# Opening of a transformer kernel by contraction halves: first modulation split in two, projection order changed

## The edit

It reorders the opening in four ways, and no load and no product is added.

1. SP loads halves 4 and 5 (scale of features 0 to 511) ahead of 2 and 3, the first unit of column block 0 behind them, then halves 2 and 3, the first unit of block 2, halves 6 and 7, and the second units of both blocks.
2. The modulation of contraction rows 0 to 511 (features 0 to 511) is done first, from modulation blocks 0 and 2; rows 512 to 1023 follow from blocks 1 and 3. `half_cols` and `half_mod` take the place of `mod_cols` and `transposed_mod`. The sums of odd blocks go to PSUM bank 4 instead of 3.
3. PE runs the first unit of column blocks 0 and 2 on the first half of h, then the second units of both (`half_unit`). `first_sums(1)`, `first_direct(1)` and `first_sums(3)` stand between and within these units. `head_sums(0)` comes behind the fourth unit and no longer within the second chunk.
4. `keep_busy` goes from 10 to 14 (each is two matmul instructions), and counters that follow from the new order change by one.

```diff
@@ -443,11 +443,8 @@
             sp.dma_start(xs[:, :, :], xr).then_inc(x_loaded, 16)
             for dst, src in ((ident[:, :], A["k_ident"]), (ones[:, :], A["k_ones"])):
                 sp.dma_start(dst, src).then_inc(small_loaded, 16)
-            for h in range(2, 6):
-                first_ada(h)
-            for h in range(6, 8):
-                sp.wait_ge(ada_used, h - 5)
-                first_ada(h)
+            first_ada(4)
+            first_ada(5)
 
             hsp, lsp = Count(h_split), Count(l_split)
             n = [0]
@@ -551,7 +548,16 @@
                 dn(base + (GRP - 1), 0)
                 n[0] += 1
 
-            for c in (0, 2, 1, 3, 4, 5):
+            columns(A["w_qkv"][0], 0, NC, (0,))
+            first_ada(2)
+            first_ada(3)
+            columns(A["w_qkv"][0], 2 * NC, NC, (0,))
+            for h in (6, 7):
+                sp.wait_ge(ada_used, h - 5)
+                first_ada(h)
+            columns(A["w_qkv"][0], 0, NC, (UK,))
+            columns(A["w_qkv"][0], 2 * NC, NC, (UK,))
+            for c in (1, 3, 4, 5):
                 columns(A["w_qkv"][0], c * NC, NC)
                 if c == 1:
                     for dst, src in ((ntri[:, :], A["k_ntri"]), (mcausal[:, :], A["k_causal"]),
@@ -821,9 +827,29 @@
             act.wait_ge(x_loaded, 16)
             act.wait_ge(dve_step, 2)
             rms_stats(True)
+
+            def half_mod(q):
+
+                scale, shift = mod(0)
+                g = 2 * q + 1
+                act.wait_ge(mod_taken, q + 1)
+                if q == 0:
+                    act.wait_ge(xt_ready, xt.up(4))
+                for j in range(2):
+                    k, b = 2 * g + j, ps[:, 4 + g, j * S:(j + 1) * S]
+                    act.activation(b, b, ACT.Identity, bias=shift[:, k:k + 1], scale=scale[:, k:k + 1]).then_inc(act_step, 1)
+                    step.up()
+                act.wait_ge(v_ready, v.up())
+                act.activation(hh[:, 4 * q:4 * q + 2, :], shifted_parts(q), ACT.Copy).then_inc(hh_ready, 1)
+                hhr.up()
+                act.wait_ge(act_step, step.value())
+                act.activation(hh[:, 2 * g:2 * g + 2, :], bank_k(g), ACT.Copy).then_inc(hh_ready, 1)
+                hhr.up()
+
             ahead(-2)
-            transposed_mod(*mod(0), 1)
+            half_mod(0)
             ahead(0)
+            half_mod(1)
 
             lin = [0]
 
@@ -877,7 +903,7 @@
             def qk_out(c):
 
                 b = 4 * (0, 2, 1, 3)[c]
-                act.wait_ge(unit_used, PLAN["qkv"] + 2 * c + 2)
+                act.wait_ge(unit_used, PLAN["qkv"] + (3 if c == 0 else 2 * c + 2))
                 act.activation(FT[:, b:b + 4, :].rearrange("p k t -> p (k t)"),
                                pair().rearrange("p a b -> p (a b)"), ACT.Copy).then_inc(act_step, 1)
                 act.wait_ge(act_step, step.up())
@@ -898,7 +924,7 @@
                 act.wait_ge(pt_evac, pte.up())
 
             act.preload_act_table_set("natural_log_exp_and_others")
-            ahead(PLAN["qkv"] + 1)
+            ahead(PLAN["qkv"] + 2)
             qk_out(0)
             ahead(PLAN["qkv"] + 3)
             qk_rs()
@@ -948,7 +974,7 @@
                 transposed_mod(*mod(which), taken)
 
             wo("wo0")
-            norm_first(1, 3)
+            norm_first(1, 4)
 
 
             silr, atr, ahr = Count(sil_ready), Count(at_ready), Count(ah_ready)
@@ -1006,7 +1032,7 @@
 
             ffn("ffn0", NFF)
             root_table()
-            norm_first(0, 5)
+            norm_first(0, 6)
             ahead(PLAN["win"])
 
 
@@ -1036,7 +1062,7 @@
             gated_high(1)
             ahead(PLAN["wout"])
             wo("wout")
-            norm_first(1, 7)
+            norm_first(1, 8)
             ffn("ffn1", NFF, True)
             ahead(PLAN["mem"])
             act.wait_ge(x_ready, xrd.up())
@@ -1572,22 +1598,59 @@
                 dve.wait_ge(ada_first[h % 6], 32 if h >= 6 else 16)
                 for k in range(UK):
                     w, s = first_halves[h][:, k, :], scol[:, UK * (h % 2) + k:UK * (h % 2) + k + 1]
-                    if k == 0 and h in (0, 2, 4, 6):
+                    if k == 0 and h % 2 == 0:
                         i = dve.tensor_scalar(acc, w, s, None, ALU.mult)
                     else:
                         i = dve.scalar_tensor_tensor(acc, w, s, acc, ALU.mult, ALU.add)
                     i.then_inc(ada_used if k == UK - 1 else ada_acc, 1)
                     dve.wait_ge(ada_used if k == UK - 1 else ada_acc, (usedd if k == UK - 1 else accd).up())
 
-            for h in (0, 1, 2):
-                first_ada(h)
+            def half_cols(q, bank):
+
+                dve.wait_ge(mod_sums, msum.up())
+                o, o1 = slice(4 * q, 4 * q + 4), slice(8 + 4 * q, 12 + 4 * q)
+                m, b, gain = ps[:, bank, 0:16], cols[:, C_BADA:C_BADA + 16], cols[:, C_NMIX:C_NMIX + 8]
+                dve.tensor_tensor(modB[:, o], m[:, o], b[:, o], ALU.add).then_inc(dve_step, 1)
+                dve.wait_ge(dve_step, step.up())
+                dve.tensor_tensor(modA[:, o], m[:, o1], b[:, o1], ALU.add).then_inc(dve_step, 1)
+                dve.wait_ge(dve_step, step.up())
+                dve.scalar_tensor_tensor(modA[:, o], modA[:, o], 1.0, gain[:, o], ALU.add, ALU.mult).then_inc(mod_taken, 1)
+                dve.wait_ge(mod_taken, mtk.up())
+
+            def half_mod(q, between=None):
+
+                scale, shift = mod(0)
+                g = 2 * q
+                if q == 0:
+                    dve.wait_ge(xt_ready, xt.up(4))
+                for j in range(2):
+                    k = 2 * g + j
+                    i = dve.tensor_scalar(shifted_parts(q)[:, j, :], ps[:, 4 + g, j * S:(j + 1) * S],
+                                          scale[:, k:k + 1], shift[:, k:k + 1], ALU.mult, ALU.add)
+                i.then_inc(v_ready, 1)
+                dve.wait_ge(v_ready, v.up())
+                if between:
+                    between()
+                dve.wait_ge(hh_ready, hhr.up())
+                dve.tensor_tensor(hl[:, 2 * g:2 * g + 2, :], shifted_parts(q), hh[:, 2 * g:2 * g + 2, :].bitcast(F32),
+                                  ALU.subtract).then_inc(h_ready, 1)
+                hr.up()
+                low(g + 1)
+
+            first_ada(0)
+            first_ada(1)
             rms_apply()
-            for h in (4, 5, 6, 7):
-                first_ada(h)
-            ahead(-2)
-            mod_cols(0, 0, 3)
-            transposed_mod(*mod(0))
+            first_ada(4)
+            first_ada(5)
+            half_cols(0, 3)
+            half_mod(0, lambda: ahead(-2))
+            first_ada(2)
+            ahead(-1)
+            first_ada(6)
+            first_ada(7)
             ahead(0)
+            half_cols(1, 4)
+            half_mod(1)
 
 
             rsr, nrm = Count(rs_ready), Count(normed)
@@ -2375,12 +2438,12 @@
 
             def first_cols(c, q, first):
 
-                return ps[:, 3, 4 * c + q:4 * c + q + 1], dict(start=first, stop=False, skip_group_check=True)
+                return ps[:, 4 if c % 2 else 3, 4 * c + q:4 * c + q + 1], dict(start=first, stop=False, skip_group_check=True)
 
             def first_sums(c):
 
                 for q in range(4):
-                    o, flags = first_cols(c, q, c == q == 0)
+                    o, flags = first_cols(c, q, c < 2 and q == 0)
                     i = pe.matmul(o, acc_of(0, c)[:, q * P:(q + 1) * P], ones[:, 0:1], **flags)
                 return i
 
@@ -2394,21 +2457,45 @@
                         i = pe.matmul(o, first_halves[h][:, k, q * P:(q + 1) * P], scol[:, UK + k:UK + k + 1], **flags)
                 return i
 
+            def half_unit(pair, q, blocks, fresh=False):
+
+                if blocks[0] == 0:
+                    pe.wait_ge(l_split, lsp.up())
+                for b in blocks:
+                    o = ps[:, pair + b // 2, (b % 2) * S:(b % 2 + 1) * S]
+                    for k in range(UK):
+                        bank_of_h(fresh and b == 0, k)
+                        cs = slice(b * P, (b + 1) * P)
+                        i = mm3(o, wh[n[0] % SPL][:, k, cs], wl[n[0] % SPL][:, k, cs], hh[:, UK * q + k, :], hl[:, UK * q + k, :],
+                                q == k == 0 and b % 2 == 0, q == 1 and k == UK - 1)
+                if blocks[-1] == UK - 1:
+                    i.then_inc(unit_used, 1)
+                    used.up()
+                    n[0] += 1
+                    lin[0] += q
+
             pe.wait_ge(small_loaded, 32)
             pe.wait_ge(ada_used, usedd.up(2))
             first_sums(0)
-            first_direct(1)
+            pe.wait_ge(xn_ready, xn.up())
+            transposes(tv, range(4))
+            pe.wait_ge(ada_used, usedd.up(2))
+            first_sums(2).then_inc(mod_sums, 1)
+            msum.up()
+            keep_busy(14, 0)
+            pe.wait_ge(mod_taken, mtk.up())
+            half_unit(0, 0, (0, 1, 2, 3), fresh=True)
```

(13 more changed lines are left out.)

## The computation

```python
sc = jax.nn.silu(c)
mod = sc @ w_ada[0] + b_ada[0]                 # 1024 -> 6144
sh_m, sc_m, g_m, sh_f, sc_f, g_f = jnp.split(mod, 6, axis=-1)
h = rms_norm(x, norm_mix[0]) * (1 + sc_m) + sh_m
qkv = h @ w_qkv[0]                             # 1024 -> 3072
# q and k are normed per head, then causal attention, @ w_o, ...
```

## The kernel as it stood

| | us |
|---|---|
| median of 3 timed runs | 1413.97 (1413.55 to 1416.56) |
| profiled execution | 1408.87 |
| its span | 1407.2 |
| first projection matmul in it | 39.02 |
| PE busy | 1336.1 (95%) |
| DVE busy | 1039.1 (74%) |
| ACT busy | 764.9 (54%) |
| POOL busy | 85.3 (6%) |

### One profiled run, no edit

The page is one execution under the profiler, slowest core; times in us unless marked ns, Lnnn a source line. Parts: engine busy times, 40 slices in busy tenths (PEclk is TensorE's granted clock), DMA queues, the critical chain, the costliest instruction groups (busy, mean ns, idle before and its releaser), DMA issues.

```text
span 1407.2 us, 19460 instructions
## 1 busy us (share of the span) xinstructions
PE 1336.1 (95%) x7464; PEld 1148.3 (82%) x7464; DVE 1039.1 (74%) x1078; ACT 764.9 (54%) x780; POOL 85.3 (6%) x81
## 2 busy tenths in 40 slices
PE   5999999999999899999999899999989989999995
PEld 5988788887899788888999788888878968888884
DVE  7887877888777765546476677888886457779996
ACT  2665534333534544433581556777765565777773
POOL 0000000000100000000000104000004000400000
PEclk9999999999999999999999999999999999999998
DMA  9997589997766575555543435999985412699990
GB/s 358 388 322 243 180 283 307 306 312 255 253 226 197 166 249 187 186 182 164 167 141 109 137 109 168 333 351 348 347 277 153 151 60 91 207 328 349 347 352 31
DMA packets 208909, 327.72 MB, mean 233 GB/s; under 512 B 9456, under 2 KB 146352, under 8 KB 208832
## 3 DMA queue, kind: packets, MB, share of 16 engines
q1 hardware_dynamic: 195536, 276.71, 58.3%
q0 software_dynamic: 13296, 49.93, 10.6%
HBM read 325.56 MB, written 1.05 MB: 232 GB/s over the span
## 4 chain that ended last, share of the span: by engine, by line
PE 82%; DVE 11%; ACT 4%; issue 2%; DMA 1%; SPq 0%; DVEq 0%; ACTq 0%
PE ps L2252 24%; PE ps L2254 23%; PE ps L2253 23%; DVE w_low L1433 3%; ACT w_high L702 2%; PE ps L2788 1%; PE ps L3000 1%; DMA small<-in_w_ada 1%; PE ps L2631 1%; DVE features L1578 1%; DVE h_low L2126 1%; PE ps L2363 1%; DVE stats L1970 1%; DVE x_rows L1961 1%; DVE small L1551 1%
## 5 line engine op out<-in xcount | busy, mean ns | idle before, releaser
L1433 DVE TENSOR_TENSOR w_low<-raw,w_high 128x2048 fp32r<-128x2048 f32 x254 | 586.1, 2312 | 241.7 <-ACT w_high L702 239.6
L702 ACT ACTIVATE w_high<-raw 128x2048 fp32r<-128x2048 f32 x254 | 484.2, 1908 | 302.0 <-PE ps L2254 279.5
L2252 PE MATMUL ps<-w_high,h_high 128*128 128x512 f32 (+1 forms) x888 | 349.9, 394 | 8.1 <-DVE h_low L1558 4.0
L2254 PE MATMUL ps<-w_high,h_low 128*128 128x512 f32 (+1 forms) x888 | 343.0, 386 | 0.0
L2253 PE MATMUL ps<-w_low,h_high 128*128 128x512 f32 (+1 forms) x888 | 342.6, 386 | 0.0
L2252 PEld LDWEIGHTS ps<-w_high,h_high 128*128 128x128 f32 x888 | 166.9, 188 | 42.8 <-issue 8.3
L2254 PEld LDWEIGHTS ps<-w_high,h_low 128*128 128x128 f32 x888 | 166.8, 188 | 34.3
L2253 PEld LDWEIGHTS ps<-w_low,h_high 128*128 128x128 f32 x888 | 167.2, 188 | 31.5 <-issue 0.2
L2252 PE MATMUL ps<-h_high,w_high 128*128 128x256 f32 x592 | 173.3, 293 | 6.5 <-DVE h_low L1558 6.5
L2253 PE MATMUL ps<-h_low,w_high 128*128 128x256 f32 x592 | 169.0, 285 | 0.0
L2254 PE MATMUL ps<-h_high,w_low 128*128 128x256 f32 x592 | 168.9, 285 | 0.0
(11 more groups left out here) (376 smaller groups left out, 1463.0 us busy)
## 6 DMA issues: line engine op xcount, KB each, us to landing
raw<-in_w_down SPq DMA_DIRECT2D x124, 512.0 KB, 5.2
raw<-in_w_gate_up SPq DMA_DIRECT2D x88, 512.0 KB, 5.5
scratch<-in_w_ada POOLq DMA_DIRECT2D x40, 1024.0 KB, 5.6
raw<-in_w_gate SPq DMA_DIRECT2D x80, 512.0 KB, 5.0
raw<-in_w_up SPq DMA_DIRECT2D x80, 512.0 KB, 6.3
raw<-in_w_qkv SPq DMA_DIRECT2D x24, 512.0 KB, 16.2
raw<-in_w_o SPq DMA_DIRECT2D x24, 512.0 KB, 4.7
raw<-in_w_in SPq DMA_DIRECT2D x24, 512.0 KB, 5.4
```

What stands on the lines that cost most here:

```text
L702: act.activation(wh[u % SPL][:, :, 0:w], raw[u % RAW][:, :, 0:w], ACT.Copy).then_inc(h_split, 1)
L1433: dve.tensor_tensor(wl[u % SPL][:, :, 0:w], raw[u % RAW][:, :, 0:w], wh[u % SPL][:, :, 0:w].bitcast(F32), ALU.subtract).then_inc(l_split, 1)
L2252: pe.matmul(o, h1, h2, start=start, stop=False, skip_group_check=True)
L2254: return pe.matmul(o, l1, h2, start=False, stop=stop, skip_group_check=True)
```

## Measured

About level: a run takes 0.38% more time than it did.

The changed kernel takes 1418.82 us (median of 5, 1417.02 to 1421.09), the kernel before 1413.58 (median of 5, 1412.12 to 1416.56). The ratio is 1.0038, 95% interval [1.0021, 1.0055]: 5.4 us slower, 3.0 to 7.8. The forecast was +3.1 us, 1417.1, with a range up to 1419.8. The profiled execution has a span of 1415.3 us (before: 1407.2). The forecast's own range of 1415.5 to 1418.5 missed it by 0.3 us, the wide one held it.

A forecast was written before the change was run, and what follows sets the result against it. PE seemed the bound from 39 us, with DVE only 0.6 us ahead at the first scores; later DVE work (+1.4) and one clock fall (+1.7) give +3.1 on 1413.97, so 1417.1 us, range 1412.0 to 1419.8.

The forecast's parts named there:

- Loads and first half: Opening: reordered loads arrive in 2.7 us steps; first modulation half's columns end at 25.2, low parts at 29.9 us.
- Filler: keep_busy(14) ahead of PE's first unit: 28 matmuls from 24.6 to 30.2 us, bounds 29.5 and 31.0.
- Work moved onto PE: Sums and first_direct(1) now between PE's units: 5.4 us of the 8.8 gained given back at full clock, leaving 3.4 lead.
- DVE's stream: DVE waits for PE's second sums, so ada(0,4) starts 2.0 us later, PE stands 4.5, first scores +1.4 us.
- The landing: POOL's loads for ada(0,5): issued 2.0 us later, landing as long after issue as before (9.6 and 10.5 us).
- The clock: PE's clock falls once, behind the one-column matmuls or the gap before the scores: +1.7 us; one-fall forecast has chance 0.38.
- rival 2: Both falls of PE's clock, at the one-column matmuls and the gap: +4.8 us, 1418.8; chance 0.25.
- Rival 1: No gate by DVE, PE's lead of 3.4 us survives: −3.4 us (1410.6) in full, −1.2 (1412.8) in part; chance 0.22.
- the working of PE alone: PE's four units and head_sums(0), without waiting for DVE, end at 60.8 us against 64.2 before: a 3.4 us lead.
- The span: Whole kernel: the 5.1 us between profiled execution and median of timed runs was taken as the same for both kernels.

The follow-up runs named there:

- fill: Changed kernel with 32 filler matmuls on PE in its gap ahead of the first attention scores; 1417.93 us, ratio 1.0029 to the kernel before.
- a_norm: Changed kernel with DVE's masks, units 6 and 7 and qk_norm(1) ahead of ada(0,5), later ada halves moved back; 1415.14 us, ratio 1.0012 to the kernel before.
- the second profile: The changed kernel itself, equal code, run once more; 1421.62 us, ratio 1.0057 to the kernel before.
- late: Kernel before the change with one more DVE instruction of 2.3 us ahead of ada(0,4); 1416.11 us, ratio 1.0018 to the kernel before.
- interleave: Changed kernel with first_direct(1) cut into four parts spread over PE's first unit, first_sums(1) behind them; 1418.33 us, ratio 1.0040 to the kernel before.
- both: Changed kernel with the edits of interleave and fill together; 1414.80 us, ratio 1.0003 to the kernel before.
- no_direct: Changed kernel without the 32 matmuls of first_direct(1), so the shift isn't the reference's; 1414.79 us, ratio 1.0008 to the kernel before.
- ai_norm2: ai_norm with the last split of w_o ahead of the second half of ada(0,9) on DVE; 1409.01 us, ratio 0.9970 to the kernel before.
- ai_norm: The DVE order of a_norm put into interleave; 1413.02 us, ratio 0.9992 to the kernel before.

## Looking back

### Why the prediction was right in kind and low in size, point by point

- **Loads and first half: right.** In the new order DVE waited for none of the modulation halves behind the first (3.04 us at 6.98, ahead of the change). The first columns came at 24.71 (24.6), the low parts ended at 29.8 (29.9), PE began at 30.31 (30.2).
- **Filler: right, in part by luck.** It ended at 30.3 as forecast. But the first unit starts at 28.49 in fill, 28.71 in a_norm and 29.31 in the second profile, behind the same filler, and the forecast's lower bound was 29.5. The same 28 matmuls last 4.9 to 5.9 us, by when the clock rises. In the changed kernel the first low part is there at 29.2, so the filler held PE for 1.1 us; whether fewer would gain, or leave the unit at the low clock, was not tried.
- **Work moved onto PE: right.** 0.8 + 3.7 + 0.8 us at the full clock, against 0.9, 3.6 and 0.9. In fill, a_norm and the second profile the clock fell within the direct matmuls, and they took 4.8 to 4.9.
- **DVE's stream: right, and it is the cause.** The split of unit 2 ended at 43.1 (43.2) and then DVE waited for PE's second sums, 2.84 us. From the columns to `ada(0,4)` were 8.2 us (8.3). In these it stood 0.77 and 2.35 us for ACT: the high parts, the activation table and the split of unit 3 are in this path, as in the forecast, and no run takes one of them out. With one fall of 1.7 the forecast puts `ada(0,4)` 3.7 us later; it was 3.6. late shows that this stream is the gate in the kernel before, fill that the gap is a pure wait, a_norm that the gap goes when the norm no longer stands behind `ada(0,5)`.
- **The landing: a term that was too short by 1.0 us.** 10.5 us were carried over for the second load; it took 11.5, and so the last norm ended 4.6 us later than before, with `ada(0,4)` 3.6 later. DVE waited 2.73 us, 1.5 more than before. The load took 11.4 to 11.6 us in interleave, fill, both and the second profile too, but 10.1 in late and 10.0 in no_direct. Why is open: the unit loads of SP come at other times there, and no run separates that.
- **The clock: right in the price, wrong in the number of falls.** The forecast counted one fall, +1.7 us. Both came, in the profile of the changed kernel and in its second one. In the first profile they cost 1.5 us (14.69 against 13.16 us from the first unit to the second sums) and 1.6 (19.5 against 17.9 us from the first scores to the second). In other executions of the same rows they cost up to 3.1 (fill) and 2.7 (no_direct, 77.14 to 97.76), so that the price fits is in part luck. The case that came true is rival 2, priced at +4.8; the trace has 5.64 at the second scores: 4.8 and 1.0 for the landing, less 0.2. That the median of 1418.82 meets rival 2's 1418.8 is chance: the timed runs have +5.2 by the medians, from a base that was 0.4 lower. The rule of the Trainium skill ("TensorE: Matmul & The Clock Gate", section "HAM oscillation — how this bites in real kernels") was put beside rival 2; the trace agrees at the gap (5.21 us idle, then a clock of 0.55 from 81 to 84.5), and at the direct matmuls, where PE did not wait, the clock fell as well.
- **Rival 1 fell** as written: PE's lead did not survive by itself. It does survive in ai_norm2, 3.6 us against the 3.4 that the working of PE alone had (30.2 + 23.0 + 5.4 + 1.7 + 0.4 is 60.7 there, not 60.8, which changes nothing).
- **The span** grew by 8.1 us, 2.5 more than at the second scores: 0.8 of it lies between 160.56 and the first ffn matmul (170.12; before 163.66), where the windows show more low clock (mean 0.74 against 0.91 from 155 to 175), the rest in later stages that the change doesn't touch. The span overstates it, as the profiled execution of the kernel before, 1408.87, is 4.7 us faster than the median of its timed runs; those put the total at 5.4.

### What to carry to other kernels

An engine without a pause in the timeline need not be the only bound: look at the stream of its partner for how far it is ahead (0.6 us here), and do not count all of that partner's waits for loads as room if the loads are issued by its own progress (in late 0.4 of 2.6 us was room). A head start for one engine is worth only what the slowest stream behind it allows, so order that stream by when its results are needed, and then look for the next wait that the postponed work causes. Small matmuls that are moved from idle time between full ones cost more than their duration if the clock falls behind them; spread over the full ones, they cost only themselves (13.16 us in interleave, which is a unit and a half, 8.64, and 40 one-column matmuls at 0.113 each, 4.52).

### What the runs showed of the hardware

- With forty one-column matmuls in a row on a busy PE the clock fell to the 1.2 GHz level in each of four profiled executions, behind them in the changed kernel and within them in the second profile, fill and a_norm. Cut into groups of 8 behind 12 full ones each (the last with the 8 of the sums behind it), it fell in none of four (interleave, both, ai_norm, ai_norm2). In no_direct, with 8 in a row behind a wait of PE of 1.75 us, there was a low stretch from 42.0 too.
- PE's clock rows say 1.00 for the whole opening of the kernel before, but for the changed one 0.50 from 23.5 to 28 us, at the same pace of the filler, 0.22 to 0.23 us a matmul:

```profile
20.00:23.50 3.50, 0.85 (x8) 0.98 1.05 388
23.50:28.00 4.50, 4.50 (x22) 0.50 1.05 386
```

  In the second profile of the changed kernel, equal code, the same window says 1.00 for 22 matmuls at the same pace. So in these traces the clock's row can't be relied on ahead of its first change; the pace of a known matmul can.
- The length of a low stretch differs between executions of equal code (3.4 and 6.8 us at the direct matmuls in the changed kernel and in its second profile, with the scores 0.7 us later in the second), and so do those far behind the change. The medians of the changed kernel, 1418.82 and 1421.62, differ by 2.8 us; whether this is the reason was not tried.
